# GpSimd's high part of a panel behind VectorE's low part of y, and the first ring panel's low part one job later

## The chip, the cores and the metric

The kernel runs on the 8 cores of one Trainium2 chip. The metric is device time in microseconds, that of the slowest core. A time is the median of several runs of the same program. On this kernel a difference of under about 0.2% (0.8 us) can't be told from no change.

## What is computed

One layer of a streaming encoder over 2048 frames of 1024 channels, in float32:

```
h = RMSNorm(x);  z = h W_in + b_in  ->  qa ka va ga | qf kf vf gf forget | ma mb
ya = sliding-window attention(qa, ka, va; sinks, relative bias) * silu(ga)
yb = softmax(qf.kf/8 + c_t - c_s, s <= t) vf * silu(gf),   c = cumsum(log sigmoid(forget))
out = x + RMSNorm((sigmoid(ma) * (ya W_a) + sigmoid(mb) * (yb W_b)) W_out)
```

Each core owns two blocks of 128 frames (columns 0 to 255 of `h_own`) and computes keys and values of all 16 blocks for them.

## The kernel before

**Two parts for every number.** Each matmul of float32 data runs as three of float16: every operand is split into a high part (the value rounded to float16) and a low part (what is left), and high x high, high x low and low x high are summed in PSUM. A weight panel is 1024 x 128 numbers. It is loaded to `w_stage` (a ring of three places), its high part is a scaled copy (ScalarE, L1095, for most panels; GpSimd, L954, for those of `plan.pool_hi`), and its low part is a difference of the staged panel and the high part (VectorE, L1274, `low_part`). The results go to one of four places (`w_ring` 0 to 2, `w_spare`), each free when the job that used its old panel has ended (`wait_place`). SyncE loads a staged panel once the low part of the panel three before it is made (`load_w`, L807).

**One list of steps.** The class `Schedule` writes the order of the whole kernel by hand into `plan.steps`, and each engine walks that list and does what it has in each step. A step never waits by itself; semaphores order the engines. ("job", j) is a projection: 24 matmuls of TensorE (L1590 for values, L1597 for the rest) into one bank; ("evac", j) is its way out, ScalarE first (L1017, L1024), then VectorE (L1204, L1210, L1216); ("split", panel) is a panel's high and low part and the next load.

**Front stage (to about 215 us).** Tiles of x come in pieces. For piece p the steps are ("sq", p) (ScalarE squares and sums rows, L1071), ("root", p) (ScalarE's root L1082, VectorE's reciprocal L1301 and the diagonal matrices L1308), ("ss", p) (two matmuls of TensorE on the diagonals, L1548), the norm (VectorE, L1332) and ("hilo", p) (high part by ScalarE L1115, low part by VectorE L1346 or GpSimd L933). They are laid between the jobs by `job_and_stage`. Around the change the list is: job k(0,2), squares of piece 3, evac k(0,2), **split q(1,0)**, job k(0,3), root of piece 3, evac k(0,3), job v(2,0), evac v(2,0), job ss 3, norm 3, job v(2,1). Here k(0,j) are jobs on the core's own frames (L1624 for the early ones) and q(1,0) is the first panel of the ring; its job comes after job v(3,0). At ("prepare",) GpSimd clears parts of `q16` and makes a mask (L925).

**Head stage (about 220 to 338 us).** The list `ORDER` is laid over the 8 heads, one period for each, with kinds of several heads side by side. A period has the scores (L1650, L1661) into two banks, VectorE's bias and maxima (L1402, L1409), exponentials on ScalarE (L1142), turns on TensorE (L1709), their two parts (ScalarE L1158, VectorE L1438 = `pt_lo`), the products with the values (L1686, L1688 = PV), one projection job of a gate (L1597) and one or two panels. After each second head the pair's y is made: turned (L1714), ("y") VectorE L1462, L1463, L1466 into `y_gated`, ("y_hi") ScalarE L1170, ("y_lo") VectorE L1470, which counts up `y_lo_done`. The pairs' y are used by the branch jobs after the heads (L1565).

From step ("S", 0, 0) on the panels of gates and merge gates have their high part on GpSimd, in the order of the list. GpSimd may run ahead of the other engines: a high part starts as soon as the panel is loaded and its place is free. Its other work there is a copy of the sinks (L990) and the scaling of y (L999 = `y_norm`), one each for a head.

Of the kernel before, what the change touches and what calls it, by code (L numbers as in the profile page):

```python
# [158 lines left out]
class Schedule:  # L159


    def __init__(self):
# [99 lines left out]
        add(("prepare",))  # L262
        for j in range(PAIRS):
            job_and_stage(("k", 0, j))
            if j == 2:
                split_ahead()
        for c in range(1, len(CHUNKS)):
            jobs = [("v", slot_of(t), g) for t in CHUNKS[c] for g in range(2)] + [("k", c, j) for j in range(PAIRS)]
# [155 lines left out]
def build(nc, x_tiles, x_natural, x_own, w_v, w_p, data_c, shape_c, rel_c, offsets, g_post, out):  # L424
# [131 lines left out]
    with ExitStack() as ctx:  # L556
# [66 lines left out]
        y_lo_done = sem("y_lo_done")  # L623
# [14 lines left out]
        def wait(eng, s, value):  # L638

            if value > 0:  # L640
                eng.wait_ge(s, value)
# [83 lines left out]
        def w_parts(panel):  # L725
            if panel[0] == "v":
                i = panel[1]
                return [wv16[:, part, :, i * VP:(i + 1) * VP] for part in range(2)]
            if panel[0] == "k":
                return [wk16[:, panel[1], part, :, :] for part in range(2)]  # L730
            if panel[0] == "wout":
                return [w_out16[:, panel[1], part, :].rearrange("p (k n) -> p k n", n=P) for part in range(2)]
            if plan.place_of[panel] == RING:
                return [w_spare[:, part, :, :] for part in range(2)]
            return [w_ring[:, plan.place_of[panel], part, :, :] for part in range(2)]

        def wait_place(eng, panel):

            if panel in plan.ring and plan.freed_by[panel] is not None:
                eng.wait_ge(projected, plan.freed_by[panel] + 1)  # L740
            elif panel in plan.ring and plan.place_of[panel] == RING:
                eng.wait_ge(squared, plan.tiles_squared)
# [153 lines left out]
        @block.gpsimd  # L896
        def _(pool):
            steps = [0]

            def chain(ins):  # L900

                steps[0] += 1
                ins.then_inc(pool_step, 1)
                pool.wait_ge(pool_step, steps[0])

            pool.memset(ones[:, :], 1.0).then_inc(prepared, 1)
            pool.memset(eps[:, :], EPS).then_inc(prepared, 1)
            pool.wait_ge(prepared, 2)
            pool.affine_select(ident[:, :], ones[:, :], [[-1, P]], ALU.is_equal, 0.0, base=0, channel_multiplier=1
                               ).then_inc(prepared, 1)  # L910
            pool.wait_ge(consts_loaded, 16)
            pool.tensor_scalar(b32[:, :], data[:, D_B:D_B + NBC + P], SC_W, 1.0, ALU.mult, ALU.mult).then_inc(prepared, 1)
            pool.tensor_scalar(bhalf[:, :], data[:, D_B:D_B + NBC], 0.5, 1.0, ALU.mult, ALU.mult).then_inc(prepared, 1)
            done = [0, 0, 0]
            for st in plan.steps:
                if st[0] == "prepare":

                    wait(pool, h_lo, done[0])
                    wait(pool, w_lo_pool, done[1])
                    for odd, _rows, other in halves():  # L920
                        chain(pool.memset(q16[other, 0, 1, odd * H // 2:(odd + 1) * H // 2, :], 0.0))
                        chain(pool.memset(q16[other, 1, 1, :, :].rearrange("p (i b) n -> p i b n", b=2)[:, :, odd, :], 0.0))
                    pool.tensor_copy(ident_b[:, :], ident[:, :]).then_inc(prepared, 1)
                    chain(pool.memset(causal_b[:, :], 0.0))
                    pool.affine_select(causal_b[:, :], causal_b[:, :], [[-1, P]], ALU.is_ge, NEG, base=0,  # L925
                                       channel_multiplier=1).then_inc(prepared, 1)
                    pool.wait_ge(prepared, 7)
                elif st[0] == "hilo" and st[1] >= FIRST:
                    p = st[1]
                    done[0] += 1  # L930
                    c, cols = piece_columns(p)
                    pool.wait_ge(h_hi, p + 1 - EARLY_X)
                    pool.tensor_tensor(by_tile(h_of(c, 1), cols), x_piece(p), by_tile(h_of(c, 0), cols),  # L933
                                       ALU.subtract).then_inc(h_lo, 1)
                elif st[0] == "evac" and st[1][0] == "q":
                    _, br, i = st[1]
                    pool.wait_ge(act_took, plan.jobs_by_act[plan.job_no[st[1]]])

                    wait(pool, h_lo, done[0])
                    wait(pool, w_lo_pool, done[1])  # L940
                    for odd, rows, other in halves():
                        ins = pool.tensor_copy(q16[other, br, 0, 2 * i + odd, :], q16[rows, br, 0, 2 * i + odd, :])  # L942
                        if odd == 0:
                            chain(ins)
                    done[2] += 1
                    ins.then_inc(q_twice, 1)
                    pool.wait_ge(q_twice, done[2])
                elif st[0] == "split" and st[1] in plan.pool_hi:
                    panel = st[1]
                    i = plan.stage_no[panel]  # L950
                    pool.wait_ge(*loaded_w(i))

                    wait_place(pool, panel)
                    pool.tensor_scalar(w_parts(panel)[0], w_in_stage(panel), SC_W, 1.0, ALU.mult, ALU.mult  # L954
                                       ).then_inc(w_hi_pool, 1)
                elif st[0] == "split" and st[1] in plan.pool_panels:
                    panel = st[1]
                    n = plan.pool_panels.index(panel)
                    done[1] += 1
                    stage = w_in_stage(panel)  # L960
                    pool.wait_ge(w_hi, plan.act_hi.index(panel) + 1)
                    if panel == ("v", 2):
                        wait_split(pool, ("v", 1))
                    pool.tensor_scalar(stage, stage, SC_W, 1.0, ALU.mult, ALU.mult).then_inc(w_scaled, 1)
                    pool.wait_ge(w_scaled, n + 1)
                    pool.tensor_tensor(w_parts(panel)[1], stage, w_parts(panel)[0], ALU.subtract).then_inc(w_lo_pool, 1)
                elif st[0] == "band":

                    pool.wait_ge(band_loaded, 16 * P // REP)
                    pool.wait_ge(shapes_loaded, 16)  # L970
                    wait(pool, h_lo, done[0])
                    wait(pool, w_lo_pool, done[1])
                    chain(pool.tensor_copy(band[:, :, 3 * DH:4 * DH], band[:, :, 0:DH]))
                    pool.memset(band[DH:P, :, 0:DH], NEG)
                    chain(pool.memset(band[DH:P, :, 3 * DH:4 * DH], NEG))
                    pool.memset(band[0:DH, :, 2 * DH:3 * DH], NEG)
                    chain(pool.tensor_scalar(band[0:DH, :, 3 * DH:4 * DH], band[0:DH, :, 3 * DH:4 * DH],
                                             shp[0:DH, Q_HALO:Q_HALO + 1], 1.0, ALU.add, ALU.mult))

                    pool.wait_ge(projected, plan.job_no["k", len(CHUNKS) - 1, PAIRS - 1] + 1)  # L980
                    chain(pool.memset(va_st[DH:P, 2, :, :, :], 0.0))
                    pool.memset(va_st[0:DH, 3, :, :, :], 0.0).then_inc(band_done, 1)
                    pool.wait_ge(band_done, 1)
                elif st[0] == "bias" and st[2] == SWA:
                    h = st[1]

                    if h >= 2:
                        pool.wait_ge(exp_done, NG * (h - 1))
                    for b in range(2):
                        ins = pool.tensor_copy(l_rows[h % 2][:, L_SINK[b]:L_SINK[b] + 1], data[:, D_SINK + h:D_SINK + h + 1])  # L990
                    ins.then_inc(sink_set, 1)
                elif st[0] == "y_norm":
                    h = st[1]
                    j = h // 2
                    pool.wait_ge(y_summed, h + 1)
                    if j >= 2:

                        pool.wait_ge(turned, plan.turn_no["YT", j - 2] + 1)
                    pool.tensor_tensor(y_nat[:, j % 2, :, h % 2, :], ysum[:, h % 2, :, :],  # L999
                                       inv[:, h % 2, :].unsqueeze(2).to_broadcast([P, 4, DH]), ALU.mult  # L1000
                                       ).then_inc(y_normed, 1)
# [889 lines left out]
```

## Time and profile before

| | us |
|---|---|
| median of 3 runs (lowest, highest) | 389.56 (388.91, 389.83) |
| the profiled execution | 388.31 |
| its span, slowest core (core 2) | 386.6 |
| spans of all cores | 384.7 to 386.6 |
| granted TensorE clock of the cores | 0.995 to 0.999 of full speed |

Busy shares of the span on core 2: TensorE 96%, VectorE 67%, ScalarE 54%, GpSimd 22%. A line of the timeline gives the start in us, the duration in us (of all, where several follow each other), engine, source line, operation, output and inputs, and in brackets the engine's idle time before it with what ended it. Matmuls are pipelined: the duration of a group is longer than the time until the next one may start, about 0.11 us for each matmul of a job.

### The profile page before, as it was taken

Reading aid. Unit: us, or ns where it says so; the run is one execution under the profiler, and the core shown is the slowest. Engines: PE = TensorE matmul, PEld = TensorE weight load, DVE = VectorE, ACT = ScalarE, POOL = GpSimd, SP = SyncE. Lnnn points to the kernel's source line nnn. Section 1 sums busy time; section 2 is a strip of 40 time slices with the busy share of each in tenths; the row PEclk is TensorE's granted clock in tenths of the full one; section 3 lists DMA queues with packets and bytes.
Section 4 is the critical chain, followed back from the end, with each engine's and each line's share of the span. In section 5 each row is a group of like instructions: output and inputs, shape, how many; then the busy total and the mean of one; then the engine's idle time right before and its main releaser. Section 6 shows DMA issues by size and latency. Waiting matters only on the chain.

```text
span 386.6 us, 8330 instructions; the slowest of 8 cores (384.7 to 386.6 us)
## 1 busy us (share of the span) xinstructions
PE 370.8 (96%) x3183; PEld 290.3 (75%) x3183; DVE 260.8 (67%) x662; ACT 209.0 (54%) x445; POOL 86.8 (22%) x100
## 2 busy tenths in 40 slices
PE   7799899999999999999999999999999999999994
PEld 7678788457885568864688888889888888876651
DVE  4948976245634556343327569898899897787775
ACT  4568564446363453423335446676677668464623
POOL 1379200402240310402020041322231212100000
PEclk9999999999999999999999999999999999999999
DMA  7998975531628032110220559775656625477502
GB/s 210 313 334 294 280 250 164 168 105 56 204 69 273 1 109 57 56 54 2 49 35 8 165 138 256 204 204 192 202 139 198 185 90 219 169 244 235 170 2 109
DMA packets 18208, 60.04 MB, mean 155 GB/s; under 512 B 2010, under 2 KB 3578, under 8 KB 18170
## 3 DMA queue, kind: packets, MB, share of 16 engines
q1 hardware_dynamic: 18170, 59.51, 49.7%
q8 instruction: 26, 0.43, 0.4%
q14 instruction: 12, 0.10, 0.1%
HBM read 58.23 MB, written 1.28 MB: 154 GB/s over the span
## 4 chain that ended last, share of the span: by engine, by line
PE 65%; DVE 18%; ACT 5%; issue 5%; DMA 5%; SPq 2%; DVEq 0%; ACTq 0%
PE bank L1597 36%; PE bank L1590 19%; DMA w_stage<-w_p 5%; DVE probs_t L1438 3%; PE bank L1709 3%; PE bank L1661 2%; DVE w_out L1274 2%; DVE w_ring L1274 2%; ACT w_ring L1095 2%; DVE scores_odd L1402 2%; DVE branch_products L1259 1%; PE bank L1686 1%; DVE w_spare L1274 1%; PE bank L1594 1%; SPq L807 1%
## 5 line engine op out<-in xcount | busy, mean ns | idle before, releaser
L1597 PE MATMUL bank<-h_own,w_ring 128*128 128x256 f16 (+1 forms) x648 | 76.6, 275 | 0.0
L1590 PE MATMUL bank<-wv,h_chunks 128*128 128x260 f16 x672 | 76.6, 274 | 0.0
L1597 PE MATMUL bank<-h_chunks,wk 128*128 128x512 f16 (+1 forms) x384 | 74.1, 352 | 0.0
L1590 PEld LDWEIGHTS bank<-wv,h_chunks 128*128 128x128 f16 x672 | 65.7, 98 | 9.7
L1597 PEld LDWEIGHTS bank<-h_own,w_ring 128*128 128x128 f16 x648 | 62.6, 98 | 9.3
L1597 PEld LDWEIGHTS bank<-h_chunks,wk 128*128 128x128 f16 x384 | 37.5, 98 | 33.9
L1216 DVE SCALAR_TENSOR_TENSOR keys<-bank,bias,keys 64x512 f16<-64x512 f32 (+1 forms) x40 | 25.7, 643 | 42.3 <-ACT keys L1024 41.8
L1024 ACT ACTIVATE keys<-bank,bias 64x512 f16<-64x512 f32 (+1 forms) x40 | 23.9, 597 | 46.3 <-PE bank L1597 45.9
L1274 DVE SCALAR_TENSOR_TENSOR w_ring<-w_stage,w_ring 128x1024 f16<-128x1024 f32 x34 | 41.7, 1226 | 5.0 <-ACT w_ring L1095 4.2
L1158 ACT ACTIVATE probs_t<-bank 128x512 f16<-128x512 f32 x40 | 23.6, 590 | 24.7 <-PE bank L1709 24.7
L1438 DVE SCALAR_TENSOR_TENSOR probs_t<-bank,probs_t 128x512 f16<-128x512 f32 x40 | 27.0, 684 | 3.6 <-ACT probs_t L1158 3.6
L1017 ACT ACTIVATE values<-bank 128x256 f16<-128x256 f32 x32 | 12.2, 380 | 30.6 <-PE bank L1590 30.5
L933 POOL TENSOR_TENSOR h_chunks<-x_stage,h_chunks 128x2048 f16<-128x2048 f32 x5 | 20.4, 4073 | 33.8 <-ACT h_chunks L1115 33.8
L1204 DVE SCALAR_TENSOR_TENSOR forget_z<-bank,data 128x4 f32<-128x4 f32 x32 | 5.2, 164 | 31.1 <-ACT values L1017 30.7
L1332 DVE SCALAR_TENSOR_TENSOR x_stage<-x_stage,data,bank 128x256 f32<-128x256 f32 (+1 forms) x64 | 24.7, 459 | 0.1
L954 POOL TENSOR_SCALAR w_ring<-w_stage 128x1024 f16<-128x1024 f32 x15 | 17.2, 1144 | 27.7 <-DMA w_stage<-w_p 17.2
L1724 PE MATMUL bank<-w_out,merged 128*128 128x512 f16 x96 | 21.9, 379 | 0.5 <-DVE merged L1266 0.5
L1661 PE MATMUL bank<-keys,q 128*128 128x128 f16 (+3 forms) x112 | 21.4, 295 | 0.0
L942 POOL COPY q<-q 64x256 f16<-64x256 f16 x16 | 6.3, 395 | 65.8 <-ACT q L1031 42.2
L1095 ACT ACTIVATE w_ring<-w_stage 128x1024 f16<-128x1024 f32 x19 | 20.0, 1053 | 0.3
L1686 PE MATMUL bank<-values,probs_t 128*128 128x128 f16 x136 | 16.9, 220 | 0.8 <-DVE probs_t L1438 0.8
L1724 PEld LDWEIGHTS bank<-w_out,merged 128*128 128x128 f16 x96 | 9.2, 98 | 11.0 <-issue 1.2
(182 smaller groups left out, 631.5 us busy)
## 6 DMA issues: line engine op xcount, KB each, us to landing
w_stage<-w_p SPq DMA_DIRECT2D x44, 512.0 KB, 5.0
x_stage<-x_tiles SPq DMA_DIRECT2D x16, 512.0 KB, 6.0
c_row<-forget_c SPq DMA_DIRECT2D x8, 576.0 KB, 4.8
x_rows_early<-x_natural SPq DMA_DIRECT2D x8, 512.0 KB, 7.0
w_out_stage<-w_p SPq DMA_DIRECT2D x8, 512.0 KB, 5.6
x_rows<-x_natural SPq DMA_DIRECT2D x7, 512.0 KB, 8.3
c_row<-forget_c SPq DMA_DIRECT2D x8, 448.0 KB, 5.6
w_stage_early<-w_v SPq DMA_DIRECT2D x2, 520.0 KB, 8.2
```

Source lines behind the costliest of these rows:

```text
L1024: ins = act.activation(k_st[rows, 2 * i + odd, cols], src[rows, 0:cols.stop - cols.start], ACT.Identity, bias=bias(b32, "kf", i, rows))
L1095: act.activation(w_parts(panel)[0], w_in_stage(panel), ACT.Copy, scale=SC_W).then_inc(w_hi, 1)
L1158: act.activation(pt[:, v % RING, 0, 0:n], tp[t % 2][:, 0:n], ACT.Copy, scale=SC_P).then_inc(pt_hi, 1)
L1216: ins = dve.scalar_tensor_tensor(out=k_st[other, 2 * i + odd, cols], in0=src[rows, 0:cols.stop - cols.start], scalar=bias(b32, "kf", i, ro ...
L1274: dve.scalar_tensor_tensor(out=w_parts(panel)[1], in0=w_in_stage(panel), scalar=SC_W, in1=w_parts(panel)[0], op0=ALU.mult, op1=ALU.subtrac ...
L1332: dve.scalar_tensor_tensor(out=x_k, in0=x_k, scalar=data[:, D_G + k:D_G + k + 1], in1=inverse, op0=ALU.mult, op1=ALU.mult).then_inc(normed ...
L1438: dve.scalar_tensor_tensor(out=pt[:, v % RING, 1, 0:n], in0=tp[t % 2][:, 0:n], scalar=SC_P, in1=pt[:, v % RING, 0, 0:n], op0=ALU.mult, op1 ...
L1590: ins = pe.matmul(dst[:, 0:2 * VP], h_of(c, a)[:, k, t * P:(t + 1) * P], wv16[:, b, k, 2 * g * VP:2 * (g + 1) * VP], **flags)
L1597: ins = pe.matmul(dst[:, 0:n_cols], w[a][:, k, :], h_of(c, b)[:, k, 0:n_cols], **flags)
L1661: ins = pe.matmul(to, q16[:, 1, part, h, cols], k_st[:, h, s0 * P:(s0 + b - a) * P], start=part == 0, stop=part == 1 and not mask)
L1686: pe.matmul(acc_bank[h % 2][:, out_at], pt[:, v % RING, 0, r * P:(r + 1) * P], vals.rearrange("p a n -> p (a n)"), start=first, stop=False)
L1724: ins = pe.matmul(out_bank[t][half][:, :], m16[:, a, k, t * P:(t + 1) * P], w_out16[:, k, b, half * D // 2:(half + 1) * D // 2], start=k = ...
```

## The change

1. In chunk 0 of the key jobs the split of q(1,0) (high part, low part, and SyncE's load three panels on) is put after job k(0,3), its root step and its evac, and no longer ahead of them.
2. On GpSimd every high part of a panel first waits until as many low parts of y are made (`y_lo_done`) as stand ahead of its split in the list of steps. The count is 0 for the first panels, 1 from panel mg(1,4) on (the first after y_lo of pair 0), 2 from mg(1,6) on (the first after y_lo of pair 1); no such panel follows the third.

```diff
--- before.py
+++ after.py
@@ -262,7 +262,7 @@
         add(("prepare",))
         for j in range(PAIRS):
             job_and_stage(("k", 0, j))
-            if j == 2:
+            if j == 3:
                 split_ahead()
         for c in range(1, len(CHUNKS)):
             jobs = [("v", slot_of(t), g) for t in CHUNKS[c] for g in range(2)] + [("k", c, j) for j in range(PAIRS)]
@@ -911,8 +911,10 @@
             pool.wait_ge(consts_loaded, 16)
             pool.tensor_scalar(b32[:, :], data[:, D_B:D_B + NBC + P], SC_W, 1.0, ALU.mult, ALU.mult).then_inc(prepared, 1)
             pool.tensor_scalar(bhalf[:, :], data[:, D_B:D_B + NBC], 0.5, 1.0, ALU.mult, ALU.mult).then_inc(prepared, 1)
-            done = [0, 0, 0]
+            done, pairs = [0, 0, 0], 0
             for st in plan.steps:
+                if st[0] == "y_lo":
+                    pairs += 1
                 if st[0] == "prepare":
 
                     wait(pool, h_lo, done[0])
@@ -951,6 +953,7 @@
                     pool.wait_ge(*loaded_w(i))
 
                     wait_place(pool, panel)
+                    wait(pool, y_lo_done, pairs)
                     pool.tensor_scalar(w_parts(panel)[0], w_in_stage(panel), SC_W, 1.0, ALU.mult, ALU.mult
                                        ).then_inc(w_hi_pool, 1)
                 elif st[0] == "split" and st[1] in plan.pool_panels:
```

## Rows read from the trace of the kernel before

**Rows 1.** The page: the span, and the chain that ended last by engine.

```profile
span 386.6 us, 8330 instructions; the slowest of 8 cores (384.7 to 386.6 us)
...
PE 65%; DVE 18%; ACT 5%; issue 5%; DMA 5%; SPq 2%; DVEq 0%; ACTq 0%
```

**Rows 2.** Spans of cores.

```profile
core 1: 385.4 us, clock 0.997
core 2: 386.6 us, clock 0.998
```

**Rows 3.** Timeline of core 2, 38 to 59 us, all engines.

```profile
38.12 2.82 PE L1590 MATMUL bank<-wv,h_chunks 128*128 128x260 f16 x24
41.95 0.67 PE L1548 MATMUL bank<-diagonal,ones 128*128 128x256 f32 x2 [1.00 <-DVE diagonal L1308]
...
50.39 8.14 PE L1590 MATMUL bank<-wv,h_chunks 128*128 128x260 f16 x72
...
38.89 1.06 ACT L1095 ACTIVATE w_ring<-w_stage 128x1024 f16<-128x1024 f32 x1
...
39.98 1.23 DVE L1274 SCALAR_TENSOR_TENSOR w_ring<-w_stage,w_ring 128x1024 f16<-128x1024 f32 x1
41.13 0.15 DVE L1301 RECIPROCAL rms<-rms 128x2 f32<-128x2 f32 x1
41.32 0.48 DVE L1308 TENSOR_SCALAR diagonal<-ident,rms 128x128 f32<-128x128 f32 x2
...
48.61 2.29 DVE L1346 TENSOR_TENSOR h_chunks<-x_stage,h_chunks 128x2048 f16<-128x2048 f32 x1 [0.57 <-ACT h_chunks L1115]
...
40.07 1.28 POOL L925 TENSOR_SCALAR_AFFINE_SELECT causal_bf<-causal_bf 128x128 bf16<-128x128 bf16 x1 [0.15 <-POOL causal_bf L924]
```

**Rows 4.** Timeline of core 1, TensorE, 37 to 43 us.

```profile
38.48 2.82 PE L1590 MATMUL bank<-wv,h_chunks 128*128 128x260 f16 x24
41.32 0.67 PE L1548 MATMUL bank<-diagonal,ones 128*128 128x256 f32 x2
```

**Rows 5.** VectorE's instructions on y: ns min/median/max, first and last start.

```profile
L1466 DVE TENSOR_TENSOR y_gated<-y_gated,gates x4: 424/526/629, 284.9 to 338.0; 128x256 f32<-128x256 f32 x4
...
L1470 DVE TENSOR_TENSOR y_t<-y_gated,y_t x4: 682/1044/1406, 289.1 to 339.4; 128x512 f16<-128x512 f32 x4
```

**Rows 6.** Timeline of core 2, VectorE and GpSimd, pair 0.

```profile
284.91 0.63 DVE L1466 TENSOR_TENSOR y_gated<-y_gated,gates 128x256 f32<-128x256 f32 x1
...
289.09 1.40 DVE L1470 TENSOR_TENSOR y_t<-y_gated,y_t 128x512 f16<-128x512 f32 x1
...
284.22 1.04 POOL L954 TENSOR_SCALAR w_ring<-w_stage 128x1024 f16<-128x1024 f32 x1
288.91 1.04 POOL L954 TENSOR_SCALAR w_ring<-w_stage 128x1024 f16<-128x1024 f32 x1 [3.65 <-PE bank L1597]
```

**Rows 7.** Timeline of core 2, TensorE: period of pair 0, the next, the last wait.

```profile
289.89 0.22 PE L1686 MATMUL bank<-values,probs_t 128*128 128x128 f16 x1
...
291.24 0.50 PE L1650 MATMUL bank<-keys_swa,q 128*128 128x192 f16 x4 [0.42 <-DVE peak L1402]
...
293.28 2.78 PE L1597 MATMUL bank<-h_own,w_ring 128*128 128x256 f16 x24
...
302.36 0.22 PE L1686 MATMUL bank<-values,probs_t 128*128 128x128 f16 x1
...
304.79 2.79 PE L1597 MATMUL bank<-h_own,w_ring 128*128 128x256 f16 x24
...
321.54 0.66 PE L1709 MATMUL bank<-ident,scores_odd 128*128 128x128 f32 x4 [0.25 <-DVE probs_t L1438]
```

**Rows 8.** Timeline of core 2, VectorE and GpSimd: their overlap elsewhere, and the next low part.

```profile
276.97 1.05 POOL L954 TENSOR_SCALAR w_spare<-w_stage 128x1024 f16<-128x1024 f32 x1 [3.21 <-PE bank L1597]
...
277.28 0.42 DVE L1402 CUSTOM_DVE_ANT_0 scores_even<-bank,c_row 128x256 f32<-128x256 f32 x1 [0.95 <-PE bank L1661]
...
293.20 1.22 DVE L1274 SCALAR_TENSOR_TENSOR w_ring<-w_stage,w_ring 128x1024 f16<-128x1024 f32 x1
```

## The prediction

> **What bounds the kernel.** I first read the page: TensorE makes up most of the chain that ended last, but VectorE has 18% of it [rows 1]. So removed TensorE work isn't the only gain; what matters is where TensorE waits for VectorE. The spans of the cores come next, because the slowest one counts [rows 2]. Then I read the timeline around both edits. In the front stage job v(2,0) starts at 38.12 and its 24 matmuls need 2.66 us (72 need 8.14 to their modelled end, 24 need 2.82, so one follows another after 0.111). TensorE could thus begin the two matmuls of ss 3 at 40.78. It begins them at 41.95, waiting for VectorE's diagonals: 1.17 us are lost on core 2 [rows 3]. On core 1 the same sum gives 41.32 - 38.48 - 2.66 = 0.18 us [rows 4]. From there on to about 240 us TensorE has next to no waits in the waits by engine, so time won here is kept.
>
> In the head stage the two TENSOR_TENSORs of y come four times. Their shortest are 0.42 and 0.68 us, their longest 0.63 and 1.41 [rows 5]. The long ones are those of pairs 0 and 1. In pair 0 each overlaps a high part of GpSimd: L1466 (284.91) the one that began at 284.22, L1470 (289.09) the one of 288.91 to 289.95. L1470 ends at 290.49; less its undisturbed 0.68 it really began at 289.81, about when GpSimd finished [rows 6]. Pairs 2 and 3 have no such high part beside them. TensorE pays for this: from the first product with the values (289.89) to the projection job (293.28) the period of pair 0 takes 3.39 us, the next one, with the same steps and no y, 2.43 us (302.36 to 304.79) [rows 7]. That is 0.96 us lost, in waits for the bias and for the low part of the probabilities.
>
> **Edit 1, the split one job later.** VectorE's low part of q(1,0) stands from 39.98 to 41.13 ahead of the reciprocal, ScalarE's high part (38.89) ahead of the root [rows 3]. Neither is removed. Both go behind the root step and the evac of k(0,3). The diagonals then end 1.15 us earlier, at 41.80 - 1.15 = 40.65 us, and with the 0.15 us between their end and the matmul TensorE starts at 40.80. Gain on core 2: 1.15 us; on core 1: 0.18. The moved low part lies in the time in which VectorE did the evac of k(0,3), and all three end before the evac of v(2,0) as before, so norm 3 begins no later. The panel itself is wanted by job q(1,0), after two more jobs of 2.66 us and ss 3. Piece 3's low part ends at 48.61 + 2.29 = 50.90; job v(4,0), which needs it, starts at 50.39 + 2.66 = 53.05 and would now start at 51.90, still 1.0 us later [rows 3]. If that cover went, the gain would stop there. On SyncE's queue the load of q(1,3) stands between the same neighbours and only waits some 1.7 us longer for the low part; its job is seven jobs away, 18 us. Nothing moves on GpSimd's queue.
>
> One thing can cut the gain: GpSimd's mask (L925) runs from 40.07 for 1.28 us, and it has the low part beside it. Without the low part the earlier diagonals would lie beside it. The trace doesn't show that pair alone. Bounds: the mask lasts 0.2 us without its neighbour (it ends 0.22 after the low part does) and costs nothing, or it lasts at most its 1.28 and keeps the diagonals until 41.35, as late as now: a gain of 0. I take it as nearer to 0.2 us, a 128 x 128 operation, since 1024 columns of L954 take only 1.04 [rows 6]. The Trainium skill ("SBUF — State Buffer", section "Who interferes with whom") says that VectorE's tensor_scalar from SBUF to SBUF can take the port pair it shares with GpSimd, and that the first to begin blocks the other fully. By it the diagonals may have to wait for the mask; that is a rival below.
>
> What of this reaches the slowest core? At most 1.15 us, when that core is like core 2; but then the others count, and 386.6 - 1.15 = 385.45 is hardly above core 1 with 385.4 - 0.18 = 385.2 [rows 2]. I take 0.9, between 0.18 and 1.15 and nearer to core 2, because the slowest core is likely to be one that lost here.
>
> **Edit 2, GpSimd's wait.** Ten or so high parts test the count, but only two can be held by it: mg(1,4) (now 284.22) and mg(1,6). The panel behind each in GpSimd's queue, mg(0,5) (now 288.91) and mg(0,7), is held with it. With both out of the way L1466 takes 0.42 for 0.63 and L1470 0.68 for 1.41: VectorE gains 0.21 + 0.72 = 0.93 us a pair. It has no idle time from 278.2 to 292.4 in the chain of waits, so all later steps of the period move up by 0.93. The low part of y then ends at 289.09 - 0.21 + 0.68 = 289.56. GpSimd makes its two high parts to about 289.6 + 1.04 + 1.04 = 291.7. They lie beside the bias and the probabilities' low parts, which take one input from PSUM. The nearest row for such a pair is 276.97: GpSimd's 1.05 beside a bias of 0.42, neither stretched [rows 8], so I cost it at 0. (The same page's rule, that two inputs in SBUF are what contends with a reading GpSimd, agrees with this.) VectorE's low part of mg(1,4) comes at 293.20 - 0.93 = 292.27, with its high part ready since 290.6 (slack 1.6 us) and GpSimd silent since 291.7 (slack 0.5) [rows 8]. SyncE's loads wait for low parts, not high ones, so they don't move back. Behind the wait in GpSimd's queue are the sink copy and y_norm of the next head; both now start more than 2 us after 291.7 and wait for others.
>
> TensorE in the period of pair 0 can win 0.96 and VectorE gives 0.93, so 0.93 counts and TensorE's own work is late next. In the period of pair 1 the chain stays on VectorE up to the wait at 321.54 [rows 7]; there 0.93 counts too. Sum: 2 x 0.93 = 1.86, say 1.9 us. Bounds: 0 if the next wait eats it, 2 x 0.96 = 1.92. After 321.54 the chain goes through TensorE, ScalarE and VectorE to the end with no transfer in it, so the rest moves as a whole.
>
> **Sum.** On the profiled execution: 388.31 us (span 386.6 and 1.7 around it) - 0.9 - 1.9 = 385.5. The median, 389.56, is 1.25 above that execution. 389.56 - 2.8 = 386.8 us, 0.7% less.
>
> **Rivals.** (a) The mask holds the diagonals, or the slowest core is like core 1. Edit 1 gives 0.2, edit 2 its 1.9: 387.5 us. For it: the mask's place in time and the cores' spread from 0.18 to 1.17. Chance 0.22. (b) VectorE's gain in y is met by another wait (the turned probabilities from ScalarE, or TensorE's scores, which come only 0.1 us ahead of the moved bias). Edit 2 gives a third, 0.6, edit 1 0.9: 388.1 us. Against it: ScalarE has idle time ahead of each of those steps. Chance 0.07. (c) The change doesn't do what it says: the long y isn't GpSimd's doing, or the high parts wait and hit something as dear; and edit 1 gives 0.2. Time 389.4 us. Against it: both long ones end their stall at GpSimd's end [rows 6]. Chance 0.06. (d) Slower. GpSimd can't run beside the bias after all and gets in only when VectorE reaches the low part at 292.27. VectorE then waits for the high part of mg(1,4), 1.04 us, and the high part of mg(0,5) right behind it takes another 1.04 from it: 2.08 - 0.93 = 1.15 us lost a pair, 2.3 for two, less 0.9 of edit 1: 391.0 us. It decides from the point at which the first high part ends after 293.2, where it eats the 0.93. Against it stands the row of 276.97 [rows 8]. Chance 0.05. The forecast keeps 0.60.
>
> **The numbers.** Forecast 386.8. Low end: edit 1 at 1.15, edit 2 at 1.92, and 0.65 us for the spread of the runs (the lowest of before is that far under the median): 385.8. High end: 388.4, over (a) and (b), which leaves out (c), (d) and tails of the first. A difference under 0.2% (0.8 us) can't be told from none. Faster by more than that: forecast, (a) and most of (b), 0.87; within: (c) and the rest, 0.07; slower: 0.06.
>
> **What would show it.** Edit 1 right: on core 2 the diagonals come ahead of the low part of q(1,0), and ss 3 follows v(2,0) with under 0.2 us of waiting on all cores; wrong by (a) if L1308 is stretched or starts when L925 ends. Edit 2 right: all four L1466 at 0.42 to 0.43 and all four L1470 at 0.68, two pairs of high parts back to back right behind the low part of y, both long periods at 2.4 to 2.5 us instead of 3.39. Wrong if L1274 in those periods takes over 1.3 us or starts after idle time, or if a new wait of TensorE stands before 321 us. The whole is wrong if TensorE waits between 45 and 220 us where it didn't, above all ahead of v(4,0).

## The result and the profile after

The changed kernel takes 0.9925 of the time of the kernel before, with a 95% interval of 0.9896 to 0.9954. The kernel before has a median of 389.42 us in the 10 runs of that comparison. Half of the changed kernel's ten runs fell in a state of the chip with a lower granted clock on one die (413 us), and such runs are left out everywhere in this text. The median of its other five is 386.16 us (forecast 386.8). The changed kernel was timed on two more occasions: 0.9956 (0.9942 to 0.9971) and 0.9931 (0.9904 to 0.9958). So the gain is 0.4 to 0.8%, 1.7 to 2.9 us. New lines in the code shift line numbers: a number of the scalar, vector and tensor code stands 3 higher after the change (L1470 is L1473), and is shifted likewise by what an experiment adds.

The page of the profiled execution (386.16 us, span of the slowest core 384.4), and the spans of three cores, beside [rows 1, 2]:

```profile
span 384.4 us, 8330 instructions; the slowest of 8 cores (382.9 to 384.4 us)
...
PE 71%; DVE 14%; ACT 4%; DMA 4%; issue 3%; SPq 2%; DVEq 0%; ACTq 0%
```

```profile
core 0: 384.4 us, clock 0.999
core 1: 382.9 us, clock 0.996
core 2: 384.0 us, clock 0.993
```

TensorE's share of the chain grew from 65% to 71%, VectorE's fell from 18% to 14%: waits were taken out, not TensorE's work. The cores' mean span is 1.77 us less in this execution than in the profiled one of before (383.85 for 385.62).

Edit 1, on core 0 of the changed kernel, the timeline beside [rows 3]:

```profile
39.53 2.82 PE L1593 MATMUL bank<-wv,h_chunks 128*128 128x260 f16 x24
...
39.80 0.29 ACT L1085 ACTIVATE rms<-rms,eps 128x2 f32<-128x2 f32 x1
...
40.82 0.17 DVE L1304 RECIPROCAL rms<-rms 128x2 f32<-128x2 f32 x1
40.99 0.29 POOL L927 TENSOR_SCALAR_AFFINE_SELECT causal_bf<-causal_bf 128x128 bf16<-128x128 bf16 x1
41.02 0.53 DVE L1311 TENSOR_SCALAR diagonal<-ident,rms 128x128 f32<-128x128 f32 x2
...
41.09 1.06 ACT L1098 ACTIVATE w_ring<-w_stage 128x1024 f16<-128x1024 f32 x1
...
42.19 0.59 PE L1551 MATMUL bank<-diagonal,ones 128*128 128x256 f32 x2
...
42.60 1.23 DVE L1277 SCALAR_TENSOR_TENSOR w_ring<-w_stage,w_ring 128x1024 f16<-128x1024 f32 x1
```

The diagonals end at 41.55, ahead of the last matmul of v(2,0), and ss 3 begins at 39.53 + 2.66 = 42.19 without a wait. It is so on all eight cores: the time lost there, by the same sum, was 0.81, 0.18, 1.17, 0.39, 0.97, 0.41, 0.60 and 0.66 us on cores 0 to 7 (mean 0.65) and is 0.00 on each after. GpSimd's mask, 1.28 us beside the low part [rows 3], takes 0.29 without it, and the diagonals beside it take 0.53 for 0.48.

Edit 2, VectorE's instructions on y (ns min/median/max) as in [rows 5], and the timelines of pair 0 as in [rows 6, 7] (core 0):

```profile
L1469 DVE TENSOR_TENSOR y_gated<-y_gated,gates x4: 425/425/427, 284.6 to 335.8; 128x256 f32<-128x256 f32 x4
...
L1473 DVE TENSOR_TENSOR y_t<-y_gated,y_t x4: 680/682/684, 288.6 to 337.3; 128x512 f16<-128x512 f32 x4
```

```profile
288.60 0.68 DVE L1473 TENSOR_TENSOR y_t<-y_gated,y_t 128x512 f16<-128x512 f32 x1
...
291.98 1.22 DVE L1277 SCALAR_TENSOR_TENSOR w_ring<-w_stage,w_ring 128x1024 f16<-128x1024 f32 x1
...
289.47 2.05 POOL L957 TENSOR_SCALAR w_ring<-w_stage 128x1024 f16<-128x1024 f32 x2 [5.50 <-DVE y_t L1473]
```

```profile
285.69 2.78 PE L1600 MATMUL bank<-h_own,w_ring 128*128 128x256 f16 x24
...
289.62 0.22 PE L1689 MATMUL bank<-values,probs_t 128*128 128x128 f16 x1
...
290.38 0.49 PE L1653 MATMUL bank<-keys_swa,q 128*128 128x192 f16 x4
...
292.07 2.78 PE L1600 MATMUL bank<-h_own,w_ring 128*128 128x256 f16 x24
...
319.39 0.66 PE L1712 MATMUL bank<-ident,scores_odd 128*128 128x128 f32 x4 [0.25 <-DVE probs_t L1441]
```

The job ahead of y in the kernel before, core 2:

```profile
285.97 2.78 PE L1597 MATMUL bank<-h_own,w_ring 128*128 128x256 f16 x24
```

GpSimd makes its two high parts back to back from 289.47 to 291.52, 0.46 us ahead of the low part of mg(1,4), and neither is stretched (1.04 each). From the first product with the values to the projection job there are now 292.07 - 289.62 = 2.45 us for 3.39. From one projection job to the next over the period of y it was 293.28 - 285.97 = 7.31 us and is 292.07 - 285.69 = 6.38 us; in the period of pair 1 it is 315.55 - 309.17 = 6.38 us too. The wait of 0.25 at the turn after pair 1 stands as it did [rows 7].

### The profile page after: what moved, and what is told of

Its sections match the earlier page's. It is cut to its first block, busy times and chain, and to the rows that moved or that the text cites. A ratio compares the mean times of both kernels' runs of the same rounds, so it can differ in the third digit from the quotient of the medians.

```text
span 384.4 us, 8330 instructions; the slowest of 8 cores (382.9 to 384.4 us)
## 1 busy us (share of the span) xinstructions
PE 370.1 (96%) x3183; PEld 290.4 (76%) x3183; DVE 258.1 (67%) x662; ACT 209.2 (54%) x445; POOL 86.9 (23%) x100
## 3 DMA queue, kind: packets, MB, share of 16 engines
HBM read 58.23 MB, written 1.28 MB: 155 GB/s over the span
## 4 chain that ended last, share of the span: by engine, by line
PE 71%; DVE 14%; ACT 4%; DMA 4%; issue 3%; SPq 2%; DVEq 0%; ACTq 0%
PE bank L1600 37%; PE bank L1593 19%; DMA x_rows<-x_natural 4%; PE bank L1712 3%; PE bank L1664 3%; PE bank L1627 3%; DVE w_out L1277 2%; DVE w_ring L1277 2%; DVE probs_t L1441 2%; PE bank L1689 2%; DVE branch_products L1262 1%; ACT w_ring L1098 1%; SPq L807 1%; PE bank L1597 1%; PE bank L1551 1%
## 5 line engine op out<-in xcount | busy, mean ns | idle before, releaser
L1277 DVE SCALAR_TENSOR_TENSOR w_ring<-w_stage,w_ring 128x1024 f16<-128x1024 f32 x34 | 42.5, 1249 | 4.9 <-ACT w_ring L1098 4.2
L1600 PE MATMUL bank<-h_own,w_spare 128*128 128x256 f16 x144 | 16.7, 273 | 0.3 <-issue 0.3
```

What stands on the lines that cost most here:

```text
L1277: dve.scalar_tensor_tensor(out=w_parts(panel)[1], in0=w_in_stage(panel), scalar=SC_W, in1=w_parts(panel)[0], op0=ALU.mult, op1=ALU.subtrac ...
L1600: ins = pe.matmul(dst[:, 0:n_cols], w[a][:, k, :], h_of(c, b)[:, k, 0:n_cols], **flags)
```

## The experiments

Times of whole kernels scatter by as much as an effect of 1 us here, since the slowest of eight cores counts. So beside the ratio I give the span as the mean of all eight cores and of all runs of a comparison. For the kernel before it is 385.85, 386.21 and 385.65 us on the three occasions below (15, 15 and 23 runs). The runs of one kernel on one occasion put a standard error of 0.05 to 0.25 us on such a mean; the occasions were on different chips, and only kernels of the same occasion are compared closely.

**Edit 1 alone** (first occasion).

```diff
-            if j == 2:
+            if j == 3:
                 split_ahead()
```

> Edit 1 alone (the split of q(1,0) one job later, no wait on GpSimd). My theory: VectorE's diagonals of piece 3 end before job v(2,0) does, so ss 3 begins at most 0.2 us after the end of v(2,0) on all cores (0.2 to 1.2 before), and the slowest core gains 0.2 to 1.15 us: ratio 0.997 to 0.9995. Long y instructions stay at 0.63 and 1.41 us in pairs 0 and 1. Rival (the whole gain of the change is edit 1): ratio 0.9925. Rival (the mask holds the diagonals): the diagonals take over 0.7 us or begin at the mask's end, ratio 1.000.

Ratio 0.9966 (0.9933 to 0.9999); mean span 385.14, 0.71 us less. ss 3 waits 0.00 to 0.09 us on all cores, and y is as long as before:

```profile
L1466 DVE TENSOR_TENSOR y_gated<-y_gated,gates x4: 424/526/628, 285.2 to 338.2; 128x256 f32<-128x256 f32 x4
...
L1470 DVE TENSOR_TENSOR y_t<-y_gated,y_t x4: 683/1044/1404, 289.4 to 339.7; 128x512 f16<-128x512 f32 x4
```

The 0.71 us is near the 0.65 us that the cores lost at ss 3 in the profiled execution of before. That nearness is in part luck: in the two other profiles without edit 1, those of the next run and of the clearing run, the cores lost 0.39 and 0.44 us there. The rival that the whole gain is edit 1 lies just outside the interval (0.9925), and the profile speaks against the mask. The ratio itself lies just beyond the expected 0.997, with an interval that holds it.

**Edit 2 alone.** The split where it was, the wait on GpSimd as in the change.

> Edit 2 alone (the wait on GpSimd, the split where it was). My theory: all four low parts of y at 0.68 us and all four products at 0.42; from the first product with the values to the projection job 2.4 to 2.5 us in the periods of pairs 0 and 1 instead of 3.39; gain 1.9 us, ratio 0.995. ss 3 still waits on most cores. Rival (VectorE's gain is met by another wait): the same short y, but a new wait of TensorE before 321 us and a ratio over 0.998.

Ratio 0.9929 (0.9894 to 0.9964); mean span 383.93, 1.92 us less, against 1.86 forecast. All low parts of y take 0.68 us and all products of y 0.42; ss 3 still waits 0.11 to 0.83 us. On its slowest core TensorE goes from job to job over y in 292.65 - 286.27 = 6.38 us:

```profile
286.27 2.79 PE L1600 MATMUL bank<-h_own,w_ring 128*128 128x256 f16 x24
292.65 2.79 PE L1600 MATMUL bank<-h_own,w_ring 128*128 128x256 f16 x24
```

So the wait brings most of the gain, and no other wait takes its place before 321 us. The ratio says more than the span does (2.8 us at its middle); its interval holds 1.92.

**The high parts held too long.**

```diff
                     wait(pool, y_lo_done, pairs)
+                    if pairs in (1, 2):
+                        pool.wait_ge(turn_done, plan.turn_no["T", 2 * pairs + 2, 1] + 1)
```

> The changed kernel, with the high parts that now wait for the low part of y held further, until VectorE has made the low part of the probabilities behind it (some 1.6 us later, the end of pt_lo(h,1)). It tries where the slack ends. My theory: GpSimd begins at about 291.2 on the clock of the changed kernel, the low part of mg(1,4) (start 292.0) then begins as soon as the high part ends (about 292.3) or is held by the second high part until 293.3; VectorE loses 0.3 to 1.3 us a pair, TensorE the same less what it had ahead: 0.5 to 2.5 us slower than the changed kernel, so 0 to 0.4% faster or slower than the kernel before. Rival (high parts don't matter for time, only that they are away from y): same time as the changed kernel.

Ratio 0.9989 (0.9950 to 1.0029), mean span 385.48: 1.55 us more than with edit 2 alone, although edit 1 is in this kernel. y is short (0.68 and 0.42), but the profile of core 0 shows what replaces the old stretch, VectorE first and then GpSimd:

```profile
291.79 2.05 DVE L1279 SCALAR_TENSOR_TENSOR w_ring<-w_stage,w_ring 128x1024 f16<-128x1024 f32 x1 [0.38 <-POOL w_ring L959]
...
290.71 2.06 POOL L959 TENSOR_SCALAR w_ring<-w_stage 128x1024 f16<-128x1024 f32 x2 [7.40 <-DVE probs_t L1443]
292.99 1.01 POOL L995 COPY scores_even<-data 128x1 f32<-128x1 f32 x2 [0.22 <-ACT scores_even L1152]
```

VectorE stands idle for 0.38 us until the first high part is there, and then its low part takes 2.05 instead of 1.22 us because the second high part has begun: 0.38 + 0.83 = 1.2 us of VectorE lost a pair. From job to job, TensorE then needs 5.99 for 5.16 us behind y of pair 0 and 5.97 for 4.68 behind y of pair 1, the same on all cores within 0.03. That is 2.1 us for both pairs, more than the 1.86 that the short y wins, and inside the expected 0.5 to 2.5. It is the kind of loss that rival (d) of the prediction describes, brought about on purpose; the change keeps clear of it by 0.46 us.

**Only writes beside y.** In the kernel before, GpSimd clears the high part's place of the four panels and doesn't read the staged panel. The kernel leaves out the high part of these weights, and ran once (386.84 us), so it is read by its trace alone.

```diff
+                    if panel in (("mg", 1, 4), ("mg", 0, 5), ("mg", 1, 6), ("mg", 0, 7)):
+                        pool.memset(w_parts(panel)[0], 0.0).then_inc(w_hi_pool, 1)
+                        continue
```

> The kernel before, but for the four panels mg(1,4), mg(0,5), mg(1,6), mg(0,7) GpSimd only clears the place of the high part and doesn't read the staged panel; so these four projections leave out the high part of the weights. GpSimd is about as long busy at the same places. If what y waits for is GpSimd's reading of SBUF: all y instructions at 0.42 and 0.68 us, and both long periods at 2.4 to 2.5 us. If it is any instruction of GpSimd, or the traffic of its writes: 0.63 and 1.41 us stay, or some value between.

VectorE's instructions on y, and the timeline of pair 0 on core 4:

```profile
L1469 DVE TENSOR_TENSOR y_gated<-y_gated,gates x4: 424/424/424, 285.3 to 336.5; 128x256 f32<-128x256 f32 x4
L1473 DVE TENSOR_TENSOR y_t<-y_gated,y_t x4: 678/680/685, 289.3 to 338.0; 128x512 f16<-128x512 f32 x4
```

```profile
289.31 0.68 DVE L1473 TENSOR_TENSOR y_t<-y_gated,y_t 128x512 f16<-128x512 f32 x1
...
284.62 0.95 POOL L955 MEMSET w_ring<- 128x1024 f16 x1
289.31 0.95 POOL L955 MEMSET w_ring<- 128x1024 f16 x1 [3.74 <-PE bank L1600]
```

The clearing begins with the low part of y and runs for 0.95 us, yet y takes 0.68; the product of y at 285.3 lies beside the end of the other and takes 0.42. Job to job over y is 292.78 - 286.40 = 6.38 us. So it is GpSimd's reading of SBUF that holds VectorE's instruction with two inputs in SBUF. The Trainium skill ("SBUF — State Buffer", section "Who interferes with whom") has it so: such an instruction contends with a GpSimd instruction that reads SBUF, not with one that only writes it, and the one that begins later waits until the other is done. This run and the full stretch of 0.72 us in [rows 6] agree with it.

**The changed kernel again** (second occasion), beside the next one.

> The changed kernel again, beside the next one and on the same chip. My theory: ratio to the kernel before 0.9925 to 0.9945 (2.1 to 2.9 us): edit 1 some 0.3 to 1.1, edit 2 1.86. Rival (the sum of the two single edits, 0.34% + 0.71%, holds): 0.9895. In the trace: no wait of TensorE at ss 3, 6.38 us from the projection job ahead of y to the next one, in both pairs.

Ratio 0.9956 (0.9942 to 0.9971), mean span 384.09: 2.12 us less. This lies under the sum of the single edits, 0.71 + 1.92 = 2.63, by 0.5 us, which is about twice the standard error of that difference. The ratio lies above the expected 0.9925 to 0.9945 and far from the rival's 0.9895. ss 3 waits 0.33 us on core 0 and not at all on the other seven, where no wait was expected; from job to job over y it is 6.38 us in both pairs on all cores. The profile also shows the third place where the two engines meet, head 1. Core 2, VectorE, then GpSimd:

```profile
244.67 0.94 DVE L1358 SCALAR_TENSOR_TENSOR gates<-tanh,gate_z 128x256 f32<-128x256 f32 x1
...
246.75 1.00 DVE L1423 CUSTOM_DVE_ANT_0 junk_small<-peak,shapes 128x7 f32<-128x7 f32 x1
...
252.23 1.07 DVE L1358 SCALAR_TENSOR_TENSOR gates<-tanh,gate_z 128x256 f32<-128x256 f32 x1
...
244.29 1.04 POOL L957 TENSOR_SCALAR w_ring<-w_stage 128x1024 f16<-128x1024 f32 x1 [1.35 <-DMA w_stage<-w_p]
246.68 1.05 POOL L957 TENSOR_SCALAR w_ring<-w_stage 128x1024 f16<-128x1024 f32 x1 [1.34 <-DMA w_stage<-w_p]
...
251.99 1.04 POOL L957 TENSOR_SCALAR w_ring<-w_stage 128x1024 f16<-128x1024 f32 x1 [4.01 <-DMA w_stage<-w_p]
```

Here each high part starts when its transfer lands, at another moment on each core, and in these rows holds what VectorE has there. TensorE then waits 0.00 to 1.75 us between 245 and 257 us, depending on the core.

**Low part first, at head 1.**

```diff
+                    if panel in (("mg", 0, 1), ("mg", 1, 1)):
+                        wait_split(pool, ("mg", 1, 0) if panel == ("mg", 0, 1) else ("mg", 0, 1))
```

> The changed kernel, and the same idea at head 1: the high part of mg(0,1) waits until VectorE has made the low part of mg(1,0), that of mg(1,1) until the low part of mg(0,1) is made. In the traces so far GpSimd's start there goes by the landing of a transfer, so it stretches another of VectorE's instructions on each core (0.42 to 0.86 or 1.23, 0.16 to 0.99, 1.22 to 2.05), and TensorE waits 0.2 to 0.9 us at about 248 and 253 on most cores. My theory: none of these is stretched any more, TensorE's waits between 245 and 256 us sum to under 0.3 on all cores, and the kernel gains 0 to 0.6 us on the changed one (ratio 0.9985 to 1.000 of it). Rival (VectorE then waits for the high part): idle time ahead of a low part at 251, the same time or up to 0.5 us more.

Ratio 0.9925 (0.9912 to 0.9938) where the changed kernel had 0.9956, mean span 383.09: 1.00 us under the changed kernel. That is more than the 0.6 I allowed. TensorE's waits at head 1 are 0.22 us on core 2 and at most 0.1 on the other seven. VectorE and GpSimd on core 2:

```profile
247.91 1.22 DVE L1279 SCALAR_TENSOR_TENSOR w_ring<-w_stage,w_ring 128x1024 f16<-128x1024 f32 x1
...
249.25 0.55 DVE L1407 CUSTOM_DVE_ANT_0 scores_even<-bank,c_row 128x384 f32<-128x384 f32 x1
...
249.31 1.05 POOL L959 TENSOR_SCALAR w_ring<-w_stage 128x1024 f16<-128x1024 f32 x1 [5.02 <-DVE w_ring L1279]
```

It now starts behind a low part, beside the bias of the next head. This version was faster than both kernels on this occasion.

**The same rule for every later panel** (third occasion).

```diff
+                    if i > plan.stage_no["mg", 1, 0]:
+                        wait_split(pool, plan.staged[i - 1])
```

> The changed kernel, and from mg(0,1) on every high part on GpSimd waits until VectorE has made the low part of the panel before it. My theory: as in the run that did it for two panels: no stretched instruction of VectorE at head 1, 6.38 us from projection job to projection job in the periods of y, mean span of the cores 3.0 to 3.2 us under the kernel before, ratio 0.992 to 0.993. In later periods VectorE's low parts come at least 5 us apart and a high part takes 1.04, so nothing is late. Rival (a high part now comes later than its low part somewhere): idle time or over 1.3 us at a low part (L1277 with its lines moved), mean span above that of the two-panel version by 0.2 or more.

Ratio 1.0004 (0.9989 to 1.0019), mean span 386.22, slower than the kernel before by 0.57 and than the changed kernel by 2.9. My theory fell. The rival's time came true but not its reason: no low part waits or is stretched. On core 5, VectorE and then GpSimd:

```profile
255.76 1.22 DVE L1279 SCALAR_TENSOR_TENSOR w_ring<-w_stage,w_ring 128x1024 f16<-128x1024 f32 x1
256.90 0.16 DVE L1425 CUSTOM_DVE_ANT_0 junk_small<-peak,shapes 128x7 f32<-128x7 f32 x1
...
257.19 1.04 DVE L1432 TENSOR_SCALAR junk_small<-shapes,max_ab 128x7 f32<-128x7 f32 x1
...
257.17 1.04 POOL L959 TENSOR_SCALAR w_spare<-w_stage 128x1024 f16<-128x1024 f32 x1 [3.33 <-DVE w_ring L1279]
```

Behind every second low part stands the maximum of the next head, and the high part now starts right on it. An instruction on 7 columns takes 1.04 us for 0.23. From projection job to projection job this kernel needs 5.47 us there where the changed one needs 5.15, and 6.37 for 5.59 ahead of y. From the job behind head 1 to the last job of the heads that adds up to 78.00 for 74.63 us, 3.37 more; head 1 itself gives back about 0.5.

**The same rule without the count of y.**

```diff
-                    wait(pool, y_lo_done, pairs)
+                    if i > plan.stage_no["mg", 1, 0]:
+                        wait_split(pool, plan.staged[i - 1])
```

> The same rule, without the wait for the low part of y. Theory: the high part of mg(1,4) follows the low part of mg(0,4), about 1 us ahead of the low part of y, and that of mg(0,5) comes only after y; so at most 0.1 to 0.2 us of the 0.93 a pair comes back: products of y 0.42, low parts of y 0.68 to 0.85, mean span within 0.3 us of the version with both. Rival (the count of y is needed): low parts of y at 1.41 or a period of 7.3, and 1.9 us more.

Ratio 1.0009 (0.9993 to 1.0025), mean span 386.16, 0.06 us from the run above. All low parts of y take 0.68 us: the rule keeps GpSimd off y by itself, and loses at the maximum what it wins.

**The changed kernel a third time**, on the chip of these two.

> The changed kernel on the same chip as these two. Theory: mean span of the cores 2.0 to 2.6 us under the kernel before, ratio 0.9935 to 0.9955, with TensorE's waits of 0 to 1.8 us a core at head 1, different from core to core.

Ratio 0.9931 (0.9904 to 0.9958), mean span 383.36: 2.29 us less, as expected. TensorE waits 0.00 to 1.06 us a core at head 1.

## Why the prediction was right, and where it wasn't

Five jobs of TensorE split the whole span: v(2,0), and four projection jobs of the head stage, named in the table by their start on core 2 of before. The table gives the mean of the eight cores of each profiled execution, in us. "Head 1" is the two periods from the job at 244.44 to that at 257.37; they take 11.64 us where nothing waits.

| stretch | before | changed | edit 1 alone | edit 2 alone | changed, second | changed, third |
|---|---|---|---|---|---|---|
| start of v(2,0) | 38.17 | 39.12 | 38.40 | 38.57 | 39.54 | 38.11 |
| to the first job of the heads (219.09) | 180.46 | 179.74 | 179.76 | 180.20 | 179.79 | 179.83 |
| to the job ahead of head 1 (244.44) | 25.40 | 25.46 | 25.46 | 25.41 | 25.43 | 25.39 |
| head 1 (to 257.37) | 12.20 | 12.07 | 12.20 | 12.37 | 12.66 | 12.15 |
| to the last full job of the heads (333.86) | 76.49 | 74.63 | 76.49 | 74.63 | 74.62 | 74.63 |
| to the end | 52.90 | 52.83 | 52.84 | 52.86 | 52.82 | 52.83 |

**Edit 1.** The mechanism and the places were as forecast: the low part of q(1,0) behind the diagonals on VectorE's queue, ss 3 directly behind v(2,0), and nothing lost between ss 3 and the heads, since the second row falls by the wait at ss 3 and 0.07 us more (the two matmuls of ss 3 take 0.59 for 0.67). The expected wait of under 0.2 us at ss 3 was kept but for 0.33 us on one core of the second execution and 0.25 on one of the third. The mask costs the diagonals 0.05 us on core 0; a wait until its end would have been 0.26. The size was too high. The term was 0.9 us, taken between 0.18 and 1.15 in the belief that the slowest core is likely one that lost at ss 3. In the profile of edit 2 alone the slowest core waited only 0.30 us there, and 0.55 in the clearing run. The second row gives 0.4 to 0.7 us for the edit on the mean of the cores. The whole runs say 0.71, and the ratio (0 to 2.6 us) can't say more.

**Edit 2.** Forecast 0.93 us a pair and 1.86 in all; measured 0.93 a pair from job to job, 76.49 - 74.63 = 1.86 us in the traces, and 1.92 on the mean span. Short y, the two high parts back to back, the slack of 0.5 us (0.46) and the remaining wait at the turn came as written. That contention with GpSimd was the cause was argued from coincidence in the prediction; the clearing shows it. Rival (b) had no such wait, rival (c) falls with the single edits. Rival (d) was priced at 2.08 us gross a pair, 1.15 after the 0.93 won. In the run that comes nearest to it VectorE loses 1.2 us gross a pair, and TensorE 0.83 and 1.29; there the first high part begins 0.7 us before VectorE wants its low part (290.71 against 291.41), and in (d) only then, so the price itself was not tested.

**Sum.** 2.8 us forecast, 0.72%. By ratio the three comparisons give 0.75, 0.44 and 0.69%; by the mean span the changed kernel gains 2.1 and 2.3 us, so the forecast was some 0.5 us high. Of this, 0.2 to 0.5 is the term of edit 1. That the first ratio lies so near the forecast is in part luck: in that profile v(2,0) starts 0.95 us later than before, which eats what edit 1 wins, and the 1.77 us by which the mean span is shorter are mostly the 1.86 of y. This start lies at 38.2 to 38.8 us on the mean of the cores in the three profiles without edit 1 (mean 38.5) and at 38.1 to 39.5 in the eight with it (mean 38.6). What sets it was not traced.

**Head 1** was left out of the sum, because the change doesn't touch it. Its waits for VectorE were there to be read in the profile of before (at 248 and 254 us on core 2), and they are about as large with the change as without: over 11.64 us, the mean of the cores is 0.56 (before), 0.56 and 0.73 (single edits) and 0.78 (clearing), and 0.43, 1.02 and 0.51 in the three profiles of the changed kernel. So the traces don't show that leaving them out made the forecast too high, though they scatter by as much as the 0.5 us in question.

## What to carry to other kernels

Where VectorE and GpSimd work side by side, look at the shortest and longest duration of equal instructions: a stretch that ends when the other engine's instruction ends is a wait in disguise. Moving the engine with slack cost nothing here as long as its result came before its reader and its reads lay beside instructions that take one of their inputs from PSUM. Check where the held work lands. The same wait one step too late gave back all that it had won, and so did a wait for the low part before, put on every panel. To judge an effect of 1 us, split the span at fixed jobs: stretches that agree to 0.02 us on all cores show what whole runs can't.

## What the hardware showed that I hadn't expected

- A short instruction of VectorE waited as long as a long one, for what was left of GpSimd's: 7 columns (0.16 to 1.00, 0.23 to 1.04 us) as 512 (0.68 to 1.41).
- The one-input TENSOR_SCALAR from SBUF to SBUF waited just so beside a high part (1.04 for 0.23 us), while the mask of 0.29 us cost the diagonals 0.05 us (0.53 for 0.48), and 0.11 at most in the other profiles read.
- Equal programs on eight cores met in different places: at head 1 the stall is on one or another of VectorE's instructions, by core and by execution, since a landing transfer starts GpSimd's.
